# First convolution tap moved from TensorE to VectorE and ScalarE, running sums broadcast by DMA instead of chosen by matmuls

**Profiler page.** One profiled execution on the slowest core, in us unless ns is written; L12 is line 12 of the kernel. 1 busy time (PEld: TensorE's weight loads), 2 busy tenths in 40 slices (PEclk: granted clock), 3 DMA queues, 4 the chain that ended last, 5 costly groups with the idle time before them and its releaser, 6 DMA issues.

```text
span 2778.9 us, 66313 instructions; the slowest of 8 cores (2767.1 to 2778.9 us)
## 1 busy us (share of the span) xinstructions
PE 2684.7 (97%) x23448; PEld 1803.8 (65%) x23668; DVE 1223.1 (44%) x2280; ACT 1342.2 (48%) x3062; POOL 986.4 (35%) x1358
## 2 busy tenths in 40 slices
PE   6999999999989999999999999979999999999998
PEld 3445455555568887666666666656767676767775
DVE  3335677777665556555555555531111111111111
ACT  4555544444445555777777777742323232322221
POOL 4444555555532111222222222243434333333332
PEclk9999999999999999999999999989999999999999
DMA  9997787454536535565764343473111111111111
GB/s 189 179 181 159 147 164 145 124 128 123 120 77 114 105 77 123 106 144 132 153 134 107 88 107 88 107 232 110 44 51 47 51 47 51 47 51 47 51 47 35
DMA packets 412354, 293.95 MB, mean 106 GB/s; under 512 B 343680, under 2 KB 352128, under 8 KB 411520
## 3 DMA queue, kind: packets, MB, share of 16 engines
q1 hardware_dynamic: 395552, 237.23, 35.5%
q0 software_dynamic: 16480, 52.47, 10.0%
HBM read 183.10 MB, written 75.76 MB: 93 GB/s over the span
## 4 chain that ended last, share of the span: by engine, by line
PE 90%; DMA 3%; DVE 2%; issue 2%; ACT 1%; POOL 1%; SPq 0%; DVEq 0%; POOLq 0%; ACTq 0%
PE ps L765 21%; PE ps L1214 16%; PE ps L1195 16%; PE ps L929 14%; PE ps L1047 8%; PE ps L954 5%; PE ps L966 4%; DMA arena<-w_scr 1%; PE ps L1011 1%; PE ps L786 1%; DMA arena<-arena 1%; PE ps L841 0%; PE ps L1082 0%; PE ps L1079 0%; PE ps L824 0%
## 5 line engine op out<-in xcount | busy, mean ns | idle before, releaser
L765 PE MATMUL ps<-arena 128*128 128x512 bf16 x2947 | 662.8, 379 | 10.9 <-DVE arena L1547 4.5
L765 PEld LDWEIGHTS ps<-arena 128*128 128x128 bf16 x3040 | 292.0, 98 | 342.1 <-issue 8.1
L1195 PE MATMUL ps<-arena 128*128 128x128 bf16 x8192 | 465.5, 220 | 11.1 <-DMA arena<-w_scr 10.6
L1195 PEld LDWEIGHTS ps<-arena 128*128 128x128 bf16 x8192 | 462.6, 98 | 18.8 <-issue 11.4
L735 POOL TENSOR_TENSOR arena<-arena 128x512 bf16<-128x512 bf16 x256 | 278.9, 1089 | 542.7 <-ACT arena L1496 542.7
L929 PE MATMUL ps<-arena 128*128 128x256 bf16 (+1 forms) x3712 | 443.6, 274 | 3.1 <-DMA arena<-hnT_scr 2.9
L1496 ACT ACTIVATE arena<-ps 128x512 bf16<-128x512 f32 x256 | 151.8, 594 | 604.0 <-PE ps L1195 521.6
L1214 PE MATMUL ps<-arena 128*128 128x512 bf16 x1985 | 438.9, 379 | 4.3 <-DMA arena<-w_scr 1.0
L929 PEld LDWEIGHTS ps<-arena 128*128 128x128 bf16 x3712 | 361.9, 99 | 47.3 <-issue 4.0
L1214 PEld LDWEIGHTS ps<-arena 128*128 128x128 bf16 x2048 | 199.0, 98 | 235.5 <-issue 1.4
L1782 DVE SCALAR_TENSOR_TENSOR ps<-arena,ps 128x256 f32<-128x256 bf16 (+1 forms) x464 | 202.4, 482 | 234.2 <-PE ps L954 233.4
(11 more groups left out here) (164 smaller groups left out, 2872.8 us busy)
## 6 DMA issues: line engine op xcount, KB each, us to landing
arena<-xin SPq DMA_DIRECT2D x97, 512.0 KB, 4.7
hnT_scr<-arena SPq DMA_DIRECT2D x65, 256.0 KB, 3.7
arena<-hnT_scr SPq DMA_DIRECT2D x65, 256.0 KB, 3.7
w_scr<-w_ff POOLq DMA_DIRECT2D x16, 1024.0 KB, 8.5
hmid_scr<-arena SPq DMA_DIRECT2D x32, 512.0 KB, 2.7
arena<-hmid_scr SPq DMA_DIRECT2D x32, 512.0 KB, 3.6
out<-arena SPq DMA_DIRECT2D x32, 512.0 KB, 2.9
arena<-w_in POOLq DMA_DIRECT2D x56, 256.0 KB, 6.2
```

What stands on the lines that cost most here:

```text
L765: m = e.matmul(bank(pbank(c)), lhsT=hnT[i % 3][:, kc, :], rhs=wR[:, kc, c0:c0 + 512], start=(kc == 0), stop=(kc == 7))
L1195: m = e.matmul(bank((0, 1, 6)[n % 3])[:, k * T:(k + 1) * T], lhsT=w1g[g][:, kc, k * T:(k + 1) * T], rhs=h2T[j % 2][:, kc, :], start=(kc == ...
```

**Starting point.**

| what | value |
|---|---|
| time, median of 3 runs | 2780.92 us (2779.97 to 2944.32) |
| profiled execution | 2780.45 us; span of its slowest core 2778.9 us |
| cores | 2767.1 to 2778.9 us, mean granted clock 0.990 to 0.994 |
| busy over the span | PE 97%, PEld 65%, DVE 44%, ACT 48%, POOL 35% |
| chain that ended last | PE 90%, DMA 3%, DVE 2%, issue 2%, ACT 1%, POOL 1% |
| window 1000 to 1100 us (projection, convolution) | PE 98.66, DVE 57.19, ACT 55.87, POOL 11.40 us busy; DMA share 0.51 |
| window 1500 to 1600 us (scan) | PE 98.99, DVE 57.16, ACT 73.01, POOL 25.37 us busy; DMA share 0.37 |
| window 1300 to 1400 us (scan, with the feed-forward weights cast by DMA) | PE 99.06, DVE 58.61, ACT 71.22, POOL 27.86 us busy; DMA share 0.65 |

**Reference program.**

```python
# one layer over 8192 frames, chunk-causal; retention and SSD share one input projection
hn = _rmsnorm(h, norm1_w)
q, k, v, g, z, xbc, dt_raw = _split_cols(hn @ w_in)
# SSD branch, which the change acts on
conv = depthwise causal conv of xbc, 4 taps, 2048 channels
xbc = silu(conv + conv_b)                       # -> xs, bm, cm
dt = softplus(dt_raw + dt_bias)
a_cs = cumsum(dt * a, axis=chunk)
seg = a_cs[:, :, :, None] - a_cs[:, :, None, :]
lmat = exp(where(causal, seg, -inf))            # 16 heads
cb = einsum('bclgn,bcsgn->bclsg', cm, bm)       # 4 groups
y_diag = einsum('bclsgr,bcsgrp->bclgrp', cb[..., None] * lmat, xdt)
states = einsum(bm, xdt * exp(a_cs[-1] - a_cs)) # chained over chunks
y = y_diag + cm @ h_prev * exp(a_cs) + xs * d_skip
# then gate, group norm, h += [y_ret, y_ssd] @ w_out, h += relu(norm(h) @ w_ff1)^2 @ w_ff2, final norm
```

**Change tried.** Tap 0 of the convolution leaves PE. Before the matmuls, an engine writes tap 0 times the input into the PSUM bank, and the two matmuls of taps 1 and 2 accumulate onto it (`start=False`). In the stage ahead of the scan ACT writes the odd blocks and DVE the even ones, and three banks take turns where there were two; in the scan DVE writes all four blocks of a step. The 16 choosing matmuls a step go; SP broadcasts the f32 sums of four heads at a time from DRAM over 128 partitions, POOL adds the causal penalty in SBUF, and ACT exponentiates from there. The product with the triangle becomes a copy, the clamped product a plain one. The 16 DMAs that cast feed-forward weights are issued in the retention stage instead of in the scan.

```diff
@@ retention, POOL
-                    issue_to(min(40, 16 + 2 * (i - NP + 1)))
+                    t = i - NP + 1
+                    issue_to(16 + 2 * t if t <= 12 else min(56, 40 + t - 12))
@@ banks of the convolution
-    VBANK = [(6, 2, 3, 2)[(n - NB0[UP + 1]) % 4] if n >= NB0[UP + 1] else 6 if n >= 5 and n % 2 == 1 else 2 for n in range(NB0[U])]
+    VBANK = [(2, 6, 3, 2)[(n - NB0[UP + 1]) % 4] if n >= NB0[UP + 1] else (6, 5, 2)[(n - 5) % 3] if n >= 5 else 2 for n in range(NB0[U])]
@@ PE, conv
-                e.wait_ge(S["s_take"], n + 1)
-                (waits for the halo, the bank's last SiLU and its last reader)
+                e.wait_ge(S["s_preA" if of_act(n) else "s_preD"], pre_count(n))
-                    for w in range(3):
-                        m = e.matmul(..., start=(w == 0), stop=(w == 2), skip_group_check=True)
+                    for w in (1, 2):
+                        m = e.matmul(..., start=False, stop=(w == 2), skip_group_check=True)
@@ DVE (ACT has the same as an activation with Copy and a scale)
+            def pre(u, b):
+                n = NB0[u] + b
+                if of_act(n):
+                    return
+                off = 128 if u == 0 else 0
+                e.wait_ge(S["s_take"], n + 1)
+                if VPREV[n] >= 0:
+                    e.wait_ge(S["s_silu"], 2 * (VPREV[n] + 1))
+                for nm, val in bank_free(n):
+                    e.wait_ge(S[nm], val)
+                for k in range(2):
+                    blk = 2 * b + k
+                    m = e.tensor_scalar(out=bank(VBANK[n])[:, k * 256 + off:k * 256 + 256], in0=xcb[:, blk, off:256],
+                                        scalar1=C("cw")[:, 4 * blk:4 * blk + 1], scalar2=None, op0=ALU.mult)
+                m.then_inc(S["s_preD"], 1)
@@ DVE, order in a step of the scan
                 if j < NF - 1:
                     weigh_x(NP + j)
+                if more:
+                    pre(u + 1, b0)
                 if j >= 2:
                     residual(j - 2, 1)
                 y_off(j, 0)
                 y_add(j, 0)
...
                 y_off(j, 1)
                 y_add(j, 1)
                 if more:
                     tap(u + 1, b0)
+                    pre(u + 1, b0 + 1)
                 if j < NF - 1:
                     state(j, 0)
                     state(j, 1)
                 if more:
                     tap(u + 1, b0 + 1)
+                    pre(u + 1, b0 + 2)
                 if j < NF - 1:
                     to_bf(j + 1)
...
                 if more:
                     tap(u + 1, b0 + 2)
+                    pre(u + 1, b0 + 3)
                     tap(u + 1, b0 + 3)
@@ PE, a step of the scan
-                select(j, 0)
-                select(j, 1)
                 cb(j)
...
-                select(j, 2)
-                select(j, 3)
@@ SP, for step j + 1 during step j
+                for g in range(4):
+                    if j > 0:
+                        e.wait_ge(S["s_LT"], 4 * (j - 1) + g + 1)
+                    src = aT_d[j * 16 + 4 * g:j * 16 + 4 * g + 4, :].rearrange("h t -> (h t)").unsqueeze(0).to_broadcast([T, 4 * T])
+                    e.dma_start(out=flat(ab[g]), in_=src).then_inc(S["s_ab"], 16)
@@ POOL, after the gate products of step j
+            def keep(j):
+                e.wait_ge(S["s_ab"], 64 * (j + 1))
+                for g in range(4):
+                    e.tensor_tensor(out=ab[g], in0=ab[g], in1=later.unsqueeze(1).to_broadcast([T, 4, T]), op=ALU.add).then_inc(S["s_am"], 1)
@@ ACT, spread
-                e.wait_ge(S["s_sel"], 4 * j + g + 1)
+                e.wait_ge(S["s_am"], 4 * j + g + 1)
-                    m = e.activation(out=LT[:, h, :], in_=bank(5 + g % 2)[:, k * T:(k + 1) * T], func=AF.Exp,
+                    m = e.activation(out=LT[:, h, :], in_=ab[g][:, k, :], func=AF.Exp,
@@ DVE, mask and mt
-                e.tensor_tensor(out=cbm, in0=bank(3)..., in1=tri..., op=ALU.mult)
+                e.tensor_copy(out=cbm, in_=bank(3)...)
-                e.scalar_tensor_tensor(out=lt, in0=lt, scalar=BIG, in1=cbm..., op0=ALU.min, op1=ALU.mult)
+                e.tensor_tensor(out=lt, in0=lt, in1=cbm..., op=ALU.mult)
```

More of the change, by code:

```diff
@@ L35, in _cst_layout @@
     return lay, off
-CSTB_N = 128 + 128 + 16
+CSTB_N = 128 + 128
 def host_constants(NP):
@@ L59, in host_constants @@
     U = (np.arange(T)[:, None] <= np.arange(T)[None, :]).astype(np.float32)
[L61 to L69, removed]
+    cstb = np.concatenate([np.eye(T), (U - 1.0) * 1e30], axis=1)
+    return dict(U=U, kd=kd, vs=vs.reshape(T, -1), G=G, G2=G * G / DK, sdec=[float(v) for v in sdec],
                 cstb=cstb.astype(ml_dtypes.bfloat16), DT=DT.reshape(T, -1).astype(ml_dtypes.bfloat16))
 SEM_NAMES = (
-    "cst", "cstb", "dtt", "sel", "wk0", "wk1", "wk2", "wk3", "wk4", "wk5", "wk6", "wk7", "wdt", "wv0", "wv1", "wv2", "wv3", "wv4", "wv5", "wv6", "wv7", "wqg", "wS", "wO", "w1b", "w2b",
+    "cst", "cstb", "dtt", "wk0", "wk1", "wk2", "wk3", "wk4", "wk5", "wk6", "wk7", "wdt", "wv0", "wv1", "wv2", "wv3", "wv4", "wv5", "wv6", "wv7", "wqg", "wS", "wO", "w1b", "w2b",
     "k_sc", "v_sc", "qg_sc", "S_sc", "O_sc", "w1_0", "w1_1", "w1_2", "w1_3", "w1_4", "w1_5", "w1_6", "w1_7",
@@ L82 @@
     "r_osq", "r_red", "r_ry", "r_y", "r_dtev",
-    "b_v", "b_a", "b_p", "b_e", "b_aT",
+    "b_v", "b_a", "b_p", "b_e", "b_aT", "b_aTd", "s_ab", "s_am",
     "s_h0", "s_h1", "s_xB0", "s_xB1", "s_ysT0", "s_ysT1", "s_ysT2", "s_yr0", "s_yr1", "s_yr2", "s_xr0", "s_xr1", "s_hs0", "s_hs1",
-    "s_diag", "s_proj", "s_take", "s_halo", "s_conv", "s_tap", "s_silu", "s_xw", "s_st", "s_H", "s_Hbf", "s_Hd",
-    "s_pz", "s_sz", "s_sel", "s_LT", "s_cb", "s_mask", "s_MT", "s_yd", "s_yo", "s_ym", "s_ya", "s_g", "s_ysq", "s_rs", "s_ynb", "s_yT", "s_yTc",
+    "s_diag", "s_proj", "s_take", "s_preA", "s_preD", "s_halo", "s_conv", "s_tap", "s_silu", "s_xw", "s_st", "s_H", "s_Hbf", "s_Hd",
+    "s_pz", "s_sz", "s_LT", "s_cb", "s_mask", "s_MT", "s_yd", "s_yo", "s_ym", "s_ya", "s_g", "s_ysq", "s_rs", "s_ynb", "s_yT", "s_yTc",
     "s_out", "s_hm",
@@ L118, in build_program @@
     w2_d = nc.dram_tensor("w2_scr", [D_FF, D], BF16, kind="Internal").ap()
+    aT_d = nc.dram_tensor("aT_scr", [NF * 16, T], F32, kind="Internal").ap()
     ARENA = 212800
@@ L167, in build_program @@
     DTt = at(180480, [NH, T], BF16)
-    diag = at(114944, [48, T], BF16)
+    diag = at(114944, [32, T], BF16)
     xcs = [at(127232 + 8192 * k, [2, 16, T], BF16) for k in range(2)]
@@ L186, in build_program @@
     wp = at(203328, [NP * 16], F32)
-    splits = LT.rearrange("p a b -> p (a b)")[:, 0:NF * 64].rearrange("p (a b) -> p a b", b=64)
+    aTs = at(98400, [4, T], F32)
     yrT = [at(190720, [8, T], BF16), at(192768, [8, T], BF16), at(203328, [8, T], BF16)]
@@ L230, in build_program @@
     ident = cstb[:, 0:128]
-    tri = cstb[:, 128:256]
-    I8 = cstb[:, 256:272]
+    later = cstb[:, 128:256]
     nw = C("nw")
@@ L331, in build_program @@
         ["p_neg", "p_abs", "p_sp", "p_dt", "p_da", "p_shift", "p_zero"] + [f"p_sum{d}" for d in LEVELS] + ["p_tot", "p_rel", "p_w"] +
-        ["f_neg", "f_abs", "f_sp", "f_max", "f_da", "f_rel", "f_nb", "f_w", "f_pad", "f_hi", "f_r1", "f_mid", "f_r2", "splits"])}
-    BV["end"] = BV["splits"]
+        ["f_neg", "f_abs", "f_sp", "f_max", "f_da", "f_rel", "f_nb", "f_w"])}
+    BV["end"] = BV["f_w"]
     BA = {n: k + 1 for k, n in enumerate(["p_e", "p_l", "p_x", "f_e", "f_l", "f_ln", "f_ea", "f_ed", "f_x"])}
@@ L341, in build_program, with bank_free, of_act, pre_count @@
     OSC = [(0 if u == 0 else min(16, max(0, 4 * (u - UP + 3))), 16 if u == UP else min(16, max(0, 4 * (u - UP + 4)))) for u in range(UP + 1)]
-    VBANK = [(6, 2, 3, 2)[(n - NB0[UP + 1]) % 4] if n >= NB0[UP + 1] else 6 if n >= 5 and n % 2 == 1 else 2 for n in range(NB0[U])]
+    VBANK = [(2, 6, 3, 2)[(n - NB0[UP + 1]) % 4] if n >= NB0[UP + 1] else (6, 5, 2)[(n - 5) % 3] if n >= 5 else 2 for n in range(NB0[U])]
     VPREV = [max([m for m in range(n) if VBANK[m] == VBANK[n]], default=-1) for n in range(NB0[U])]
+    def bank_free(n):
+        w = [("r_y", NF)] if n in (5, 6) else []
+        if n >= NB0[UP + 1]:
+            j = (n - NB0[UP + 1]) // 4
+            if VBANK[n] == 6:
+                w.append(("s_ym", 2 * j + 2))
+            if VBANK[n] == 3:
+                w.append(("s_ya", 2 * j + 1))
+        return w
+    def of_act(n):
+        return n % 2 == 1 and n < NB0[UP + 1]
+    def pre_count(n):
+        return sum(1 for m in range(n + 1) if of_act(m) == of_act(n))
     ZB = [NB0[UP + 1]] + [min(NB0[U], NB0[pair(NP + j - 1) + 1] + 4 * ((NP + j) % 2) + 4) for j in range(1, NF)]
@@ L472, in load_h, with load_sums @@
                 e.dma_start(out=hC[j % 3], in_=hmid_d[j * T:(j + 1) * T, :]).then_inc(S[f"c_h{j % 3}"], 16)
[L474 to L482, removed]
+            def load_sums(j):
+                if j == 0:
+                    e.wait_ge(S["r_yst"], 16 * NF)
+                    e.wait_ge(S["r_PT"], 2 * NF)
```

(87 more changed lines are left out.)

28 lines of the change are left out of this document (6 added, 22 removed).

**Estimate beforehand.** The prediction took PE to bound the kernel where the change acts. From 2781 us it took 30 for the convolution stage and 12 for the scan, added 5 for the retention's casts, and reached 2744 us, range 2705 to 2778.

**Outcome.** Slower: a run takes 3.4% more time than it did.

The changed kernel takes 2873.24 us (median; 2869.34 to 2879.05): 1.0336 times the time before, 95% interval 1.0311 to 1.0361. That is 93 us slower.

A forecast was written before the change was run, and what follows sets the result against it.

The forecast's parts named there:

- The convolution stage gains 30 us: Stage ahead of the scan: most of its share of the convolution saving, 63 x 112 / 232 = 30 us, would be gained.
- The saving itself: Convolution on PE: a third of its 189.7 us, 63 us, would leave PE.
- not 105: Whole kernel: about 105 us would go if PE stayed the limit, giving 2675 us.
- The casts may cost the retention 5 us: Retention stage: the cast DMAs issued there may cost 5 us, added to the forecast time.
- The scan gains little, 12 us, because the first taps lengthen DVE's row: Scan: first taps add 2.2 to 3.4 us a step to a row of waits; gain 0.4 x 30 = 12 us.
- The step of 23.2 us: Scan: the forecast length of one step after the change, down from 23.6 us.
- the step of 23.6 us: Scan: the length of one step before the change, from which the forecast started.
- the 0.55 to 0.85 forecast: Scan: two first-tap products of 128x256 into PSUM by DVE should take 0.55 to 0.85 us.
- the sum: Whole kernel: 2781 - 30 - 12 + 5 = 2744 us, the forecast time.
- The strongest slower way, 2805 us: Scan and retention: 0.85 us first taps and delayed transposes lengthen the step by 0.8 us, the retention by 30 us.

**Why the prediction was wrong.**

The prediction was 2744 us with a range of 2705 to 2778, and a chance of 0.04 for slower by over 2%; the kernel takes 2873 us against 2780 before, 1.0336 times as long. **The main cause is the first tap that was moved off PE.** With all first taps put back on PE and the rest of the change kept, the kernel took 2797 us, 1.0058 times the time before, so 2.8% of the 3.4% are theirs: the convolution stage falls from 343.4 to 299.1 us and the scan from 721.3 to 688.2 us, 77 us in all. (A block's first tap is now a product that DVE or ACT writes into PSUM ahead of PE's two matmuls; its last tap is DVE's multiply-add behind them, and ACT's SiLU follows.) What is left of the loss is small because two things nearly cancel: the casts cost the retention about 40 us, and the choosing matmuls saved the scan 39.

- **"The convolution stage gains 30 us" was the step that failed most.** It lost 44 us (299.0 to 343.4, mean over the cores). The argument was that DVE and ACT were busy under 60% and that three banks left a new first tap few waits for a SiLU. The last part held to the letter: DVE's first taps waited 1.7 us for SiLUs. But they waited 125.4 us for ACT to take the projection out of PSUM, and that take stood behind a SiLU on ACT. Busy shares say nothing of such in-order waits. DVE's first tap of block n waited for ACT's take of block n; DVE's last tap of block n-1 stood behind it; ACT's SiLU of n-1 waited for that tap; ACT's next take stood behind the SiLU, and with it the first tap that PE needed next. With the last tap put ahead of the first tap on DVE, and nothing else, the stage took 305.1 us: 38 of the 44 us were the order. The remaining 6 us over the kernel before, with less to do for PE, show that in this better order too the saved matmuls brought nothing; there PE waited 13.7 us for first taps and 7.3 for the product that weighs x, pushed back by them.
- **The saving itself was sized too high.** A third of 189.7 us was forecast, 63 us (with the 44 us of the choosing matmuls 107, not 105). The convolution's matmuls lost 50.4 us (189.7 to 139.3); a block of six took 0.82 us of PE and one of four takes 0.60.
- **"The casts may cost the retention 5 us" was mis-sized.** They cost 40 us (801.5 to 841.3); with the casts alone back in the scan the retention took 801.8 us. PE waited 38.5 us for the transposes of k, which POOL's casts preceded by 0.13 us: they landed after 10.2 us (median), those of q, issued ahead of the cast, after 3.1, and without casts those of k after 3.3. The DMA share before, around a half, seemed to leave room, but the transposes are short links in every step's chain, and what hurt was their latency. That another place for the casts in POOL's order would avoid this is not shown; no run tried it. The Trainium skill, "DMA: Bandwidth & Descriptors", section "SWDGE vs HWDGE vs iDMA", says that the transfers issued by GpSimd and those issued by SyncE or ScalarE feed different internal queues of the same 16 DMA engines, which take turns between them. The trace agrees: SP's transpose of k, issued behind POOL's cast, took 10.2 us to land, about as long as the cast itself (9.0).
- **"The scan gains little, 12 us, because the first taps lengthen DVE's row" was right in direction and forecast twice the gain.** The scan gained 5.7 us (727.0 to 721.3). The step of 23.2 us did not follow from its terms: 2.2 to 3.4 us were added to the row and less than 2 taken off, and how much slack the row had was not said. (The two starts from which the step of 23.6 us was read, 1498.9 and 1522.5, are those of choosing matmuls; the chunk products start at 1499.41 and 1523.08, and the mean step was 727.0 / 31 = 23.45 us before and 23.27 after.) With the first taps back on PE the scan took 688.2 us, so they had cost it 33 us: in the changed kernel PE waited 45.6 us of the scan for first taps that DVE writes behind the last tap of the block before, in one case 1.40 us. Whether another order on DVE would have saved part of this was not tried. The pair of first taps took 0.87 us, just over the 0.55 to 0.85 forecast. The Trainium skill, "VectorE: DVE Perf Modes", section "Why PSUM operands drop a tier", says that an operand in PSUM caps such an instruction, and that with fp32 it runs at the plain rate. The trace agrees: 0.480 us for 256 elements into PSUM in fp32, more than the 0.426 us for 512 fp32 elements in SBUF.
- **The choosing matmuls were sized about rightly, but the sum did not count on them**: 44 us would leave PE, and with first taps on PE and casts in the retention the scan is 39 us shorter than before. The broadcasts that replace them have a price: with the casts issued beside them, one lands after 7.3 to 8.0 us instead of 3.3 or 3.4, and the scan loses 31 us of it (719.6 against 688.2). So neither of the two places tried for the casts won: 2797 us with them in the retention, 2798 us in the scan, against 2780 before. The convolution stage, where the DMA share was 0.36 to 0.51, was not tried.
- **The strongest slower way, 2805 us, saw the casts' cost (30 of 40 us) and put the rest in the scan**, where the step did not lengthen; it still counted the 30 us gain in the convolution stage and did not see the ring there.

Left open: the last 3 to 6 us in the rest of the kernel, and the granted clock. Its mean over a core was 0.990 to 0.994 before and 0.983 to 0.988 with the change, lower in stretches where PE had waited (0.97 in the retention from 600 to 850 us, where it had been 1.00); no run separates what the lower clock adds to the waits.

**What to carry to other kernels.**

Before moving work from the limiting engine to two idle ones, write down for each engine the order of its instructions and what each waits for, and go round once: a new producer put ahead of an older consumer on an in-order engine can tie two half-idle engines into a ring, here 38 us, and busy shares do not show it. Put what frees the others (the last tap) ahead of what prepares the next block. Judge a move of bulk transfers by the latency of the short transfers that will run beside them, not by the DMA share, and look at which short transfer is issued right behind a bulk one: here the one issued 2 us ahead of it was not delayed, and the one issued 0.13 us behind it was.

**What the runs showed of the hardware.**

- 1 MB casts issued by POOL raise the median landing time of SP's transposes from 3.1 to 9.4 us in the retention, at a DMA share that was 0.46 to 0.59 before. The delay falls on those issued behind a cast (10.2 us for k, 0.13 us behind) and not on those issued ahead of it (3.1 us for q, about 2 us ahead). Two kinds of bulk traffic that are each harmless in the scan (casts alone: PE busy 99.06 us of 100; broadcasts alone: 98.90) together bring the share on some cores to 0.97 to 1.01 and PE down to 82.53.
- That crowding of casts and broadcasts is uneven over the cores: scans of 701.6 to 739.6 us in one execution, against 687.0 to 688.8 without it. Since the slowest core is the time, the mean understates it.
- A product of 128x256 bf16 into PSUM in fp32 costs DVE 0.480 us and ACT 0.468 us, the same as the multiply-add with a PSUM operand (0.482): two convolution matmuls of 128x256 cost PE 0.82 - 0.60 = 0.22 us, and the products that replace them cost either engine four times as long (0.87 us a pair).
